# A decoder step on one core: the background work beside an expert stage is cut into pieces per pair of rows, and the sample group follows tile 3

## The edit

`advance(steps, p)` now runs after every pair on all three engines, and the steps carry pair numbers. Tile 3 goes through memory attention, expert queries and scores alone; the sample follows from its memory attention on. An output projection is cut into four steps of half of one bank's products (`yield` at `KC // 2`). The sample's 8 heads are chosen in one go, on 64 partitions (8 tokens x 8 heads). Its attention uses both column blocks of PE (output partitions 0 to 63 and 64 to 127), and key scores take both row halves in turn.

```diff
-FINAL_SQUARES = {PAIR_AT[H * t + 12, 7]: t for t in range(3)}
-FINAL_NORMS = {PAIR_AT[H * t + 13, 7]: t for t in range(3)}
-SAMPLE_HEADS_AT = 21
+FINAL_SQUARES = {PAIR_AT[n, 1]: t for t, n in enumerate((17, 18, 26))}
+FINAL_NORMS = {PAIR_AT[n, 5]: t for t, n in enumerate((17, 18, 26))}
+SAMPLE_HEADS_AT = 27
...
-    for head in range(H):
-        steps[SAMPLE_HEADS_AT + head].append((SAMPLE, head))
+    steps[SAMPLE_HEADS_AT].append((SAMPLE, 0))
...
+KEYS_AT, VALUES_AT, KIND_DONE = (14, 54), (41, 67), (51, 73)
+STATE_AT = 75
+OUT_AT = {PT - 1: 91, PT: 95}
+QUERIES_AT = 106
+UNITS_AT = 113
+MEM_OUT_AT = {PT - 1: 126, PT: 189}
+EXPERT_AT = {PT - 1: 134, PT: 196}
+MEM_KEYS_AT = (150, 162)
+MEM_VALUES_AT = (176, 184)
...
@@ SP
             sp.dma_start(w_mo, w_mo_rows).then_inc(mo_in, 16)
+            sp.wait_ge(mo_done, 2 * PT)
+            sp.dma_start(back.wq, wq).then_inc(wq_in, 16)
+            sp.wait_ge(qp_done, 2 * H)
+            sp.dma_start(w_mo, w_mo_rows).then_inc(mo_in, 16)
+            sp.wait_ge(scores_stored, 16 * PT)
...
+                if t == SAMPLE:
+                    sp.wait_ge(gates_ready, 1)
+                    for dst, src in ((sc_expert, expert_p[0:64, :]), (sc_gate, best_v[0:64, 0:TOPK])):
+                        sp.dma_start(dst.rearrange("b (h k) -> (b h) k", h=H), src).then_inc(scratch_stored, 16)
+                    sp.wait_ge(scratch_stored, 96)
+                    sp.dma_start(expert_s[:, :], sc_expert.rearrange("b s -> s b"), allow_slow_non_contiguous=True).then_inc(idx_ready, 16)
+                    sp.dma_start(half_gate[:, SLOTS:SLOTS + DB], sc_gate.rearrange("b s -> s b"), allow_slow_non_contiguous=True).then_inc(sample_gates_in, 16)
...
@@ POOL
-                if (n, x) == (VALUES_AT, 0):
+                values_behind = 0 <= p - KEYS_AT[0] - BG - 1 < BG // 2
+                if p == KEYS_AT[0] + BG + 1:
                     pool.wait_ge(s_sc_done, 2)
...
@@ PE, the sample's key scores
+                    def key_scores(i):
+                        pe.wait_ge(s_keyT_ready, made)
+                        for y, (bg, j0) in enumerate(runs[i]):
+                            ins = pe.matmul(banks[2][y * 64:(y + 1) * 64, :], q_mask[0:HD, bg, :], keyT[0:HD, y, :],
+                                            start=(i == 0), stop=(i == len(runs) - 1))
...
+                    for i, run in enumerate(runs):
+                        yield KEYS_AT[kind] + i
...
@@ PE, its values
+                    each = (2, 4)[kind]
                     for bg in range(BG):
+                        if bg % each == 0:
+                            yield VALUES_AT[kind] + bg // each
...
+                        for j in range(0, nj, 2):
+                            for y in range(2):
+                                ins = pe.matmul(banks[1][y * HD:(y + 1) * HD, bg * R4:(bg + 1) * R4],
+                                                vals[:, bg, (j + y) * HD:(j + y + 1) * HD],
+                                                s_probsT[:, j + y, bg * R4:(bg + 1) * R4], start=(j == 0), stop=(j == nj - 2))
...
+                out3, out_s = (output_projection(back, 2, t) for t in (3, SAMPLE))
+                for i in range(4):
+                    yield OUT_AT[3] + i
+                    next(out3)
+                    if i == 2:
+                        cat_transposes(SAMPLE)
...
+                def expert_scores(t, nth):
+                    for hh in range(H):
+                        yield EXPERT_AT[t] + hh
+                        expert_query(back, nth, hh, slice(back.at[t], back.at[t] + rows_of(t)))
...
+                yield from memory_rows(3, 2)
+                yield from expert_scores(3, 2)
...
+                yield from memory_rows(SAMPLE, 3)
+                yield from expert_scores(SAMPLE, 3)
...
 @@ DVE, the state
+                for x in range(2):
+                    yield STATE_AT + x
+                    order(tt(prods[x], states[x], halves(q_d)[x], ALU.mult))
...
+            def sample_gates():
                 dve.wait_ge(sample_gate, 2)
+                total = best_v[0:64, TOPK:TOPK + 1]
+                order(ts(total, total, 2.0, None, ALU.mult))
+                order(dve.reciprocal(total, total))
+                ts(best_v[0:64, 0:TOPK], best_v[0:64, 0:TOPK], total, None, ALU.mult).then_inc(gates_ready, 1)
...
 @@ PE, ACT and DVE
-                if p % 2:
-                    advance(steps, progress(p // 2))
+                advance(steps, p)
```

More of the change, by code:

```diff
@@ L1023, in memory_queries, with cat_transposes @@
[L1023 to L1029, removed]
+            def cat_transposes(t):
+                R = rows_of(t)
+                if t == SAMPLE:
+                    pe.wait_ge(s_cat_in, 16)
+                for half in range(2):
+                    bank = claim(half)
+                    for q in range(4):
+                        k = 4 * half + q
+                        ins = pe.transpose(bank[:, q * P:q * P + R], cat[0:R, t, k * P:(k + 1) * P], ident[0:R, 0:R])
+                    ins.then_inc(catT_done, 1)
+                    freed[half] = (catT_ready, 2 * t + half + 1)
@@ L1030, in memory_queries, with output_projection @@
+            def output_projection(grp, nth, t):
+                R = rows_of(t)
+                pe.wait_ge(w_out_in, 16 * nth)
+                pe.wait_ge(catT_ready, 2 * t + 2)
+                for half in range(2):
+                    n = 2 * t + half
                     b = grp.out_bank(n)
@@ L1055, in memory_values, with memory_probsT @@
                 freed[b] = (m_oT_ready, v + 1)
-            def memory_unit(grp, v, first, last):
-                if not last:
-                    mem_scores(grp, v + 1)
+            def memory_probsT(grp, v):
                 b = grp.probsT_bank(v)
@@ new lines, in background @@
+                    runs = ([[(bg, 0), (bg, 4)] for bg in range(BG)],
+                            [[(bg, 0), (bg + 1, 0)] for bg in range(0, BG, 2)])[kind]
+                    def key_scores(i):
[3 more added lines that the diff above has]
+                                            start=(i == 0), stop=(i == len(runs) - 1))
+                        return ins
@@ new lines, in background @@
+                    for i, run in enumerate(runs):
+                        yield KEYS_AT[kind] + i
+                        if i:
+                            key_scores(i - 1)
+                        else:
+                            pe.wait_ge(qmask_ready, 1)
+                            pe.wait_ge(key_in[kind], (16 * BG, 16)[kind])
+                            claim(2)
+                        for y, (bg, j0) in enumerate(run):
+                            bank = claim(y)
+                            for q in range(4):
+                                j = j0 + q
+                                ins = pe.transpose(bank[0:HD, q * P:(q + 1) * P], keys[:, bg, j * HD:(j + 1) * HD], ident)
+                            ins.then_inc(s_keyT_done, 1)
+                            made += 1
+                            freed[y] = (s_keyT_ready, made)
@@ L1227, in background @@
+                    yield KEYS_AT[kind] + len(runs)
+                    key_scores(len(runs) - 1).then_inc(s_sc_done, 1)
+                    freed[2] = (s_max, 2 + kind)
+                    yield KEYS_AT[kind] + len(runs) + 3
                     bank = claim(0)
@@ L1257, in background @@
+                for i in range(4):
+                    yield OUT_AT[SAMPLE] + i
+                    next(out_s)
+                yield OUT_AT[SAMPLE] + 4
+                transpose_rows(hn3[:, 3, :], P)
+                yield OUT_AT[SAMPLE] + 8
+                transpose_rows(hn3[:, SAMPLE, :], DB)
+                for hh in range(HM):
+                    yield QUERIES_AT + hh
+                    memory_query(back, 2, hh)
                 v0 = HM * back.tiles[0]
+                yield UNITS_AT - 2
```

655 lines of the change are left out of this document (318 added, 337 removed).

## The program it belongs to

```
h += W_out [ retention (8 heads) | NSA attention (8 heads, 2 kv groups) ](RMSNorm(h))
h += memory cross-attention (4 heads over 256 memory tokens)(RMSNorm(h))
h += PEER(RMSNorm(h)):
    q = x @ wq -> 8 heads x 2 halves of 64;  scores of 128 keys per half
    top 16 of each half, top 16 of the 256 sums -> 16 experts of 16384 per head
    out = sum over 8 x 16 experts of softmax(top) * gelu(x . u[expert]) * v[expert]
y = RMSNorm(h)
```

## The kernel as it stood

| | us |
|---|---|
| runs, median (lowest to highest) | 2374.31 (2373.06 to 2378.94) |
| the profiled execution, its own time | 2377.95 |
| its span, first to last instruction | 2376.1 |
| PE busy | 1642.0 |
| DVE busy | 1360.5 |
| ACT busy | 403.7 |
| POOL busy | 650.6 |

### One profiled run, no edit

The page is one execution under the profiler, slowest core; times in us unless marked ns, Lnnn a source line. Parts: engine busy times, 40 slices in busy tenths (PEclk is TensorE's granted clock), DMA queues, the critical chain, the costliest instruction groups (busy, mean ns, idle before and its releaser), DMA issues. The chain is left out here.

```text
span 2376.1 us, 24181 instructions
## 1 busy us (share of the span) xinstructions
PE 1642.0 (69%) x8217; PEld 693.9 (29%) x8217; DVE 1360.5 (57%) x4295; ACT 403.7 (17%) x1217; POOL 650.6 (27%) x560
## 2 busy tenths in 40 slices
PE   5999998879794785786366566765664564655564
PEld 2334685535451221433021222431231111111111
DVE  2200026810217667456955675657776989999855
ACT  2000234612311220020101112101110100000101
POOL 0000000000005435423422343232443434444442
PEclk9999978989796897586678787667886757677777
DMA  7211600053009879878888997889999999999996
GB/s 217 71 42 64 205 11 1 3 186 124 36 1 377 355 297 410 354 289 310 316 343 325 381 390 318 354 333 360 393 381 418 396 381 351 395 395 385 391 385 278
DMA packets 124994, 654.73 MB, mean 276 GB/s; under 512 B 22960, under 2 KB 34256, under 8 KB 56928
## 3 DMA queue, kind: packets, MB, share of 16 engines
q0 software_dynamic: 78016, 562.07, 59.4%
q1 hardware_dynamic: 41816, 82.86, 10.2%
q10 hardware_dynamic: 5040, 8.26, 1.0%
HBM read 642.78 MB, written 14.55 MB: 277 GB/s over the span
## 5 line engine op out<-in xcount | busy, mean ns | idle before, releaser
L1362 PE MATMUL row_sum<-arena 64*64 64x512 f32 x4096 | 739.5, 852 | 587.2 <-DVE arena L2324 571.9
L767 POOL DMA_INDIRECT arena<-in_peer_uv,expert x512 | 594.0, 1160 | 1389.4 <-PE row_sum L1362 840.7
L2288 DVE CUSTOM_DVE_ANT_0 arena<-arena 128x1024 f32<-128x1024 f32 x520 | 637.0, 1225 | 333.4 <-DMA arena<-in_peer_uv,expert 322.1
L1362 PEld LDWEIGHTS row_sum<-arena 64*64 64x64 f32 x4096 | 174.3, 175 | 1110.3 <-DVE arena L2324 813.4
L1578 ACT ACTIVATE arena<-arena 128x2 f32<-128x2 f32 x260 | 53.2, 205 | 1135.9 <-DVE arena L2288 1135.3
L816 PE MATMUL bank<-arena 128*128 128x512 f32 (+2 forms) x288 | 119.9, 571 | 0.0
L1781 DVE TENSOR_TENSOR arena<-arena 128x256 f32<-128x256 f32 (+5 forms) x20 | 6.4, 320 | 197.3 <-ACT arena L1439 197.3
L816 PE MATMUL row_sum<-arena 128*128 128x512 f32 (+3 forms) x272 | 109.7, 558 | 0.0
L2307 DVE TENSOR_TENSOR arena<-arena 128x128 f32<-128x128 f32 x256 | 75.1, 293 | 8.4 <-DVE arena L2297 0.4
L1581 ACT ACTIVATE arena<-arena 128x2 f32<-128x2 f32 x260 | 53.3, 205 | 125.7 <-DVE arena L2294 125.6
L2324 DVE SCALAR_TENSOR_TENSOR arena<-arena 128x128 f32<-128x128 f32 x256 | 74.0, 289 | 0.1
(11 more groups left out here) (314 smaller groups left out, 2055.9 us busy)
## 6 DMA issues: line engine op xcount, KB each, us to landing
arena<-in_w_in SPq DMA_DIRECT2D x6, 2048.0 KB, 7.8
arena<-in_w_out SPq DMA_DIRECT2D x2, 4096.0 KB, 24.1
arena<-in_peer_uv,expert POOLq DMA_INDIRECT x512, 9.1
arena<-in_w_mq SPq DMA_DIRECT2D x2, 2048.0 KB, 12.6
arena<-in_peer_wq SPq DMA_DIRECT2D x2, 2048.0 KB, 11.2
arena<-in_w_mo SPq DMA_DIRECT2D x2, 2048.0 KB, 18.9
sc_scores<-arena ACTq DMA_DIRECT2D x4, 1024.0 KB
arena<-in_cache_mem_k SPq DMA_DIRECT2D x2, 2048.0 KB, 11.5
```

The costliest lines, as they stand in the source:

```text
L767: pool.indirect_dma_start(out=ring[k], out_offset=None, in_=a["peer_uv"], in_offset=bass.IndirectOffsetOnAxis(ap=idx, axis=0)).then_inc(ro ...
L1362: ins = pe.matmul(row_sum[r][o * HALF:(o + 1) * HALF, cols], spread[tokens, p % SPREADS, y, :], ring[k][tokens, D + half * 512:D + (half + ...
L2288: return dve.tensor_tensor_reduce(out=ring[k][:, 0:D], in0=ring[k][:, 0:D], in1=other, scale=1.0, scalar=0.0, op0=ALU.mult, op1=ALU.add, a ...
```

## A guess before measuring

Bound: a seven-row ring where gathers, dots and TensorE wait for each other, no engine full. 728.8 to first dot, 1370 pairs, 115 bytes, 10 state halves, 24 waits, 20.1 end: 2268 us span, forecast 2270 (2225 to 2340, about 0.82).

## Measured

Run time went down by 4.2%.

| | before | after |
|---|---|---|
| median of the runs, us | 2376.62 (4 runs, 2373.06 to 2379.31) | 2278.52 (4 runs, 2263.58 to 2280.98) |
| profiled execution, us | 2377.95 | 2280.98 |
| its span, us | 2376.1 | 2279.2 |
| expert stage, first dot to the last pair's first dot, us | 1627.2 | 1527.0 |
| from there to the end, us | 20.1 | 20.4 |

The ratio is 0.9575 (0.953 to 0.962). Against the 2270 forecast it is 8.5 us more. The whole gain lies in the expert stage.

A forecast was written before the change was run, and what follows sets the result against it.

The forecast's parts named there:

- 1370: Expert stage: all 260 pairs of rows (259 intervals) at an undisturbed 5.29 us each, 1370 us.
- 115: Expert stage: loads and stores beside the gathers, old and new, add 115 us net (100 to 130).
- The mechanism (A): Expert stage: background spread over pairs ends the stalls from bursts; forecast 2270 us (2235 to 2310), chance 0.62.
- (a): Before pair 31, POOL waits for the sample's key scores, delaying all later gathers: 6 us (2 to 12).
- (b): Turns 48 to 54: the window rows' load takes 44 us against 32 available; wait of 10 us (0 to 20).
- (c): Output weights, issued about turn 87, need 35.3 us and are used at turn 91: wait of 5 us (0 to 15).
- (d): Second load of the expert weights has 6 pairs, 32 us, for some 24 to 35: wait of 3 us.
- (e): TensorE's 13.2 us wait for a cache load goes, as pieces get 26 to 37 us against 11.5.
- D: Rival, slower: background between pairs' matmuls delays freed slots; 2400 us with half on the path, 2535 with all; chance 0.06.
- C: Rival: loads share engines with gathers and TensorE waits at their use, 56 us in place of 18; 2310 us, chance 0.16.
- B: Rival, faster yet: TensorE's fast clock frees slots earlier, pairs run at 4.96 us; 2185 us, chance 0.12.
- E: Rival, no change: the stall moves to another engine one for one; 2376 us, chance 0.04.

The follow-up runs named there:

- one column block: The changed kernel with the sample's cache attention on output partitions 0 to 63 only, values one after the other: 2282.74 us, ratio 0.9586.
- the values alone: The kernel before with only the sample's values cut into four pieces, one per turn of two pairs, and following steps moved back: 2385.18 us, ratio 1.0027.
- the later steps: The changed kernel with POOL's key-score wait three pairs later, window keys ten pairs after release, what follows seven turns later: 2277.43 us, ratio 0.9567.
- the eighth slot: The changed kernel with one more slot for gathered rows from row 217 (pair 108) on, in unused attention output memory: 2257.09 us, ratio 0.9472.

## Looking back

### Why the prediction was right

The sum gave 1519 us for the stage (1370 + 115 + 10 + 24), and it took 1527. The start was 731.8 in place of 728.8, the end 20.4 in place of 20.1. Span 2279 against 2268.

- *The mechanism (A)* holds. No background group of TensorE is over 4.3 us (25.25 before; the sign asked for 4), and the stalls' excess fell by 155 us, which is more than the 100 gained; against it stand the 6.3 MB (16 to 18 us) and the longer median pair, which overlap. Taking spreading away brings back 26 us at every second pair and 198 at every eighth.
- *What a pair costs*, 5.29: the median is 5.44, 0.15 more. Times 259 that is 39 us, but the bytes' term already held some of it: a pair that a load slows by 0.2 us is in the median as well as in the 115. My sign "5.0 to 5.5 in nearly every stretch" did not come: by 16 pairs the stretches lie between 5.24 and 6.37 a pair, 13 of the 16 above 5.5. It was badly put, since it left the bytes out. How the stage divides between the 1370 and the 115 no run shows; that their sum fits is better shown than either, and in part luck. The 11 us taken off the bytes for room was a guess: the same rates (396 and 412 GB/s over 1370 us) would give 53.
- *Bytes*: the 15 us for 6.3 MB were measured at 16 to 18, and VectorE waited 11.4 at the broadcast for my 10. The column transfers cost 1.2 us and not 4. One figure was misread in the sum: the 66.8 us of value gathers hold eleven pairs, not ten (first dots of pair 30 and 41), so that term is 8.6 and not 13.9.
- *Waits.* (a) Pairs 30 and 31 took 10.9 and 8.1 us, 8.4 over two of 5.3; I had 6. (b) The window keys landed after 46.8 us (44 predicted), and pair 55 took 14.1, 8.8 over; I had 10. The working with one packet of each queue in turn gave both. (c) The output weights took 34.3 us, pairs 87 to 90 took 7.2, 8.2, 8.9 and 7.9, 11 over four; I had 5, and had looked for it as a wait at turn 91. It came in the pairs before, while the load ran beside the gathers. (d) The second expert weights landed after 32.7 us, ahead of their first use, so no wait is seen there; I had 3. (e) The memory keys' wait of 13.2 us is gone; the pieces landed after 18.8.
- *State in halves*: pairs 75 to 84 took 65.2 us, 12.3 over ten of 5.29, for my 10 and the state's bytes of 5.
- *Waits over 10 us*: of POOL's, those at pairs 30 and 56 were foreseen; one of 11.2 at pair 211, behind the broadcast, was not.
- *Sample chosen at one go*: tile 3's stretch went from 353.8 to 382.8 us, since it now holds the second expert weights, the sample's queries and the broadcast. VectorE's share of it fell from 0.92 to 0.72, under the 0.85 foreseen. But my 13 us from it aren't shown: 49 us of VectorE put back cost 4.
- *D* (slower): a pair's background on the ring's path would have shown with one column block, which costs nothing measurable. Its own sign stayed away too: by my count of the trace the 124 pairs in which TensorE ran background took 5.8 us in the mean (median 5.2), under the 6 named. The background is off the path as long as each turn has one step.
- *C* (loads in place of bursts): true in kind, since each large load is now seen in the pairs beside it, and small in size: 20 us at (b) and (c). TensorE's one long wait at a load is the 11.9 us at pair 55, against the 40 named as the sign.
- *B* (clock): refuted for this change. The granted clock of the stage is 0.74 in both kernels; TensorE's gaps between pairs stayed, 529 us of waiting for coefficients against 567. What failed is my step from "spread" to "dense". The rule that I took from the Trainium skill (TensorE: Matmul & The Clock Gate, "Why this matters for your kernels"), that dense work keeps the clock up, isn't tested by that, since the gaps stayed. The windows above don't settle it either: the three with background have 0.82, 0.85 and 0.70, the two without any 0.61 and 0.73.
- *E*: wrong for the change, but what the medians show of the values alone and of the later steps: there a stall was taken away and the time stayed. What took the gain back isn't shown in either.
- *DMA share and rate*: 0.98 and 392 GB/s for the 0.97 and 393 asked for.

So the prediction was right by its mechanism. The terms that could be measured by themselves are off by 1 to 6 us each; the pair's 1370, the largest, was not, and its fit rests on the bytes beside it. What the prediction lacked is the way round the ring: it took the pair's time as a constant of the kernel where it is a quotient, 18.4 to 20.2 us over half the number of slots. That would have pointed to the eighth slot as a thing to try, though not to its size: a way round that stayed at 18.4 would give 4.6 us a pair, and 5.05 was measured.

Open: what takes back the gain of the values alone in all but the fastest runs; why the rest of the way round shrank from six slots to seven; and where the 11 us went that the later steps had won by pair 80 and lost by the last.

### What to carry to other kernels

In a ring of gathers, first work out the way round (time per turn times turns in flight) and compare it with the landing: while it doesn't grow as slots are added, look for memory for one more slot before anything else; the seventh slot was worth 201 us here (0.78 a pair), the eighth 21 to 23 over 151 of the 260 pairs (some 0.15 a pair). Cut background into steps shorter than the slack of a turn and give every turn one, with each load's landing under load, not alone, as the distance between its issue and its use. When the transfers are near full (a share of 0.98 here), a stall that is taken away may be given back later, as half of the 21 us of the later steps was; price what is left by bytes, which came out within 3 us for the 6.3 MB.

### What the runs showed of the hardware

- A DMA share of 0.99 isn't yet the rate: with it the changed kernel moved 398 GB/s from pair 106 on, and with one gather more in flight the engines moved 408 at 1.00; 417 was the most in a stretch of 16 pairs.
- Two queues that both had work got about as many packets through as each other, whatever their size (487 and 489). So a 2 MB load in packets of about 1 KB beside gathers of 8 KB rows landed after 46.8 us. While the broadcast ran, its queue's packets were as large as the gathers' (291 with 1.98 MB from 1990 to 2000 us, against 300 with 2.20 MB) and took half of the engines' time, 47.2%; there the gathers stalled.
- 2048 elements of 4 bytes that lie apart took 1.2 us of the 16 engines' time: 5.6% of 16 times 21 us over 2080 packets is 9 ns a packet on its engine. The small packets that I had priced them by took 53 ns each.
